# Query projection of the attention layer: from plain fp32 matmuls to split hi/lo matmuls with packed inputs

## The chip, the cores and the metric

The kernel runs on all 8 cores of one Trainium2 chip as one program per core, each on its own data. The metric is device time in microseconds (us) of the slowest core.

## What is computed

One inference step of a two-layer streaming encoder over 1024 channels: a gated linear attention (GLA) layer with a SwiGLU, then shared keys and values for a chunk-band attention layer with a SwiGLU. The change concerns the queries of the second layer:

```python
hn = _rmsnorm(h, norm_mix[l])
q = (hn @ w_q).reshape(B, T, ATT_HEADS, ATT_DH)      # w_q: 1024 x 1024
s = jnp.einsum('bqhd,bkhd->bhqk', q, k, preferred_element_type=jnp.float32)
s = s * (ATT_DH ** -0.5) + bias[None]
p = jax.nn.softmax(s, axis=-1)
```

Each core has 144 query rows (16 of a running stream, 128 of its own part of the prompt) and 656 rows for keys and values.

## The kernel before

The program is five phases (PHASES): prefix, GLA, the tail of layer 0, attention, the tail of layer 1. Weights arrive in units of 128 x 1024 floats (512 KB) in a fixed order (ATT_UNITS: 8 key units, 8 value units in pairs, 8 query units, one for each pair of heads). There are two ways to use a unit.

The split way (Weights.fetch first branch, round, lower, ready; function features L285 to L297, rows L310 to L319 for the values; all matmuls stand at lines L220 to L222 in product): SyncE (SP) loads the unit into a ring of 4 raw slots (L135), ScalarE (ACT) rounds it to an fp32r copy w_hi (L152), GpSimd (POOL) writes the remainder w_lo (L158), again rings of 4. The activations have a hi and a lo part too, and TensorE (PE) does three fp32r matmuls for each of the 8 slices of 128 channels: hi with hi, w_lo with x_hi, w_hi with x_lo. A slot of the raw ring is free once POOL has lowered the unit 4 before; a slot of the hi and lo rings is free once the bank that the unit 4 before filled is full.

The plain way (the second branch of fetch, late_slot, plain; function plain_features L299 to L307, matmul L306): from unit PLAIN_FROM on, SP loads the unit and PE uses it as it is, in one fp32 matmul for a slice. The trace shows two records for each plain matmul. The late slots are 12: the 4 raw ones and 8 (w_late) which lie where w_hi and w_lo were. PLAIN_FROM is the first query unit, so the query projection and all of the last phase are plain.

In the attention phase PE goes through the list order: keys (kk), sums, values (kv, four groups q of six row tiles), then the eight query fills (kq 0 to 7), each into a PSUM bank of its own. Then follows a software pipeline over 18 items (16 heads, 2 stream groups): scores on PE (L1284, L1285), bias and row maximum on DVE (L1456), exponential on ACT (L1388), normalising on DVE (L1462, L1464), transposes on PE (L1305), a copy on ACT (L1398), values on PE (L1317). ACT casts weights at fixed places of its own program: more() at the first and last row tile of each group of values. DVE makes q_x (the normed input, 128 x 144 for each slice, L1435) after the last transposed norm factor, and moves each full query bank to qt with one tensor_scalar (L1439). POOL lowers all split units of the phase, and then makes the bias of each item (L1483) from the mask and a raw bias that SP loads. On SP's queue the order is: split units, the query units, mask (L1238), two raw biases (L1233), the key and value caches (L1241, L1242), and then for each further item its raw bias and one unit of the last phase; the raw bias of item n waits until POOL has made the bias of item n-2. PE's scores wait until the last 8 banks of the list are emptied.

Of the kernel before, what the change touches and what calls it, by code (L numbers as in the profile page):

```python
# [18 lines left out]
ALU = mybir.AluOpType  # L19
# [3 lines left out]
P = 128  # L23
D = 1024
DK = D // P
# [59 lines left out]
N_UNITS = STARTS[-1]  # L85


PLAIN_FROM = STARTS[3] + 2 * DK
LATE_RING = RAW_RING + 2 * W_RING


def f32(ap):
    return ap.bitcast(F32)
# [205 lines left out]
def plain_features(pe, c, u, key, x, cols, count=DK, ready=None):  # L299

    w = c.w.plain(pe, u)
    out = c.banks.open(pe, key)[:, :cols.stop - cols.start]
    for k in range(count):
        if ready:
            ready(k)
        m = pe.matmul(out, w[:, k * P:(k + 1) * P], x[:, k, cols], start=k == 0, stop=k == count - 1)  # L306
    return m.then_inc(c.banks.filled, 1)  # L307


def rows(pe, c, u, key, x_hi, x_lo, first, ready=None):  # L310
# [856 lines left out]
def attention(nc, c, a):  # L1167
# [14 lines left out]
    with semaphores(nc) as sem, ExitStack() as ctx:  # L1182
        place = c.scratch()
        rms, q_x, rms_rows = c.rms, place("k_q_x", [P, DK, LN]), place("k_rms_rows", [P, NT])
        v_s = place("k_v_s", [DEC_S, D])
        qt = place("k_qt", [P, PAIRS, LN])
        probs, pt = place("k_probs", [P, 2, KEYS]), place("k_pt", [P, 2, KT, P])
        top, total, rec = (place(f"k_{n}", [P, HEADS + GROUPS]) for n in ("top", "total", "rec"))
        place = c.region(c.b_at)
# [5 lines left out]
        mask, raw, bias = place("k_mask", [P, KEYS]), place("k_raw", [P, 2, KEYS]), place("k_bias", [P, 2, KEYS])  # L1195
        qz = place("k_qz", [P, PAIRS, 2 * DEC_S])
        names = ("q_done", "cache_in", "raw_in0", "raw_in1", "mask_in", "biased", "scored", "topped",
                 "exped", "inverse", "scaled", "turned", "pt_made", "mixed", "kept", "qz", "rms", "q_made")
        s = {n: sem(f"k_{n}") for n in names}
        raw_in = [s["raw_in0"], s["raw_in1"]]  # L1200
        block = ctx.enter_context(nc.Block())
# [19 lines left out]
        @block.sync  # L1221
        def _(sp):
            sp.dma_start(a["cache_k_out"][:CACHE - DEC_S], a["cache_k_rows"][DEC_S:]).then_inc(c.caches_sent, 16)
            sp.dma_start(a["cache_v_out"][:CACHE - DEC_S], a["cache_v_rows"][DEC_S:]).then_inc(c.caches_sent, 16)
            for u in range(STARTS[3] + RAW_RING, PLAIN_FROM + RAW_RING):
                c.w.fetch(sp, u)

            def fetch_bias(n):
                kind, h = ITEMS[n]
                if n >= 2:  # L1230
                    sp.wait_ge(s["biased"], n - 1)
                src = a["bias_own"][h] if kind == "own" else a["bias_stream"][h]
                sp.dma_start(raw[:, n % 2, :width(ITEMS[n])], src).then_inc(raw_in[n % 2], 16)  # L1233

            c.banks.full(sp, ("kv", 3, NT - 1))
            for u in range(PLAIN_FROM + RAW_RING, STARTS[4]):
                c.w.fetch(sp, u)
            sp.dma_start(mask, a["mask"]).then_inc(s["mask_in"], 16)  # L1238
            for n in range(2):
                fetch_bias(n)  # L1240
            sp.dma_start(kc, a["cache_kt"]).then_inc(s["cache_in"], 16)  # L1241
            sp.dma_start(vc, a["cache_v_rows"].rearrange("(i p) d -> p i d", p=P)).then_inc(s["cache_in"], 16)  # L1242
            for n in range(2, len(ITEMS)):
                fetch_bias(n)
                if n < 2 + LATE_RING:
                    c.w.fetch(sp, STARTS[4] + n - 2)
            for key in order:
                c.banks.taken(sp, key)
            sp.dma_start(a["k_late"], kt[:, :, LATE]).then_inc(c.caches_sent, 16)
            sp.dma_start(a["v_own"], v[:, KT - 1, :]).then_inc(c.caches_sent, 16)  # L1250
            sp.dma_start(a["cache_v_out"][CACHE - DEC_S:], v_s).then_inc(c.caches_sent, 16)
            sp.wait_ge(c.caches_sent, 5 * 16)

        @block.tensor
        def _(pe):
            for key in order:
                kind = key[0]
                if kind == "kk":
                    features(pe, c, U["att_k", key[1]], key, c.a_hi, c.a_lo, HALVES[key[2]])
                elif kind == "kv_sum":  # L1260
                    out = c.banks.open(pe, key)
                    pe.matmul(out[:, :HALF], c.ones, c.acc[:, HALVES[key[1]]]).then_inc(c.banks.filled, 1)
                elif kind == "rt":
                    pe.wait_ge(s["rms"], 2)
                    first, n, _ = TILES[key[1]]
                    out = c.banks.open(pe, key)
                    pe.transpose(out[:n, :P], rms[:, first:first + n], c.ident).then_inc(c.banks.filled, 1)
                elif kind == "kv":
                    rows(pe, c, U["att_v", key[1], 0], key, c.a_hi, c.a_lo, TILES[key[2]][0])
                else:  # L1270
                    plain_features(pe, c, U["att_q", key[1]], key, q_x, slice(0, LN), DK,
                                   (lambda k: pe.wait_ge(s["q_made"], k + 1)) if key[1] == 0 else None)
            for n in range(max(0, before - BANKS), before):
                pe.wait_ge(c.banks.emptied[n % BANKS], n // BANKS + 1)

# [79 lines left out]
        @block.scalar  # L1355
        def _(act):
            nxt = [STARTS[3] + AHEAD]

            def more():
                c.w.round(act, nxt[0])  # L1360
                nxt[0] += 1

            for key in order:
                kind = key[0]
                if kind == "kk":
                    if key[2] == 0:
                        more()
                elif kind == "kv_sum":
                    cols = HALVES[key[1]]
                    bank = c.banks.full(act, key)  # L1370
                    c.banks.done(act.activation(rms[:, cols], bank[:, :HALF], ACT.Sqrt, bias=c.eps, scale=1.0 / D), key)
                elif kind == "kv":
                    q, i = key[1:]
                    if i == 0:
                        more()
                    n = TILES[i][1]
                    bank = c.banks.full(act, key)
                    f = slice(q * GDV, (q + 1) * GDV)
                    c.banks.taken(act, ("rt", i))
                    c.banks.done(act.activation(v_s[:, f] if i == SAMPLE else v[:, i, f], bank[:n, :GDV], ACT.Copy,  # L1380
                                                scale=rms_rows[:n, i:i + 1]), key)
                    if i == NT - 1:
                        more()

            def exponential(n):
                w = width(ITEMS[n])
                act.wait_ge(s["topped"], n + 1)
                act.activation(probs[:, n % 2, :w], probs[:, n % 2, :w], ACT.Exp, scale=-1.0, bias=top[:, n:n + 1],  # L1388
                               accum_out=total[:, n:n + 1]).then_inc(s["exped"], 1)

            def keep_turned(n):
                w = width(ITEMS[n])
                act.wait_ge(s["turned"], n + 1)
                if n >= 2:
                    act.wait_ge(s["mixed"], n - 1 if n - 2 < HEADS else HEADS + 4 * (n - 1 - HEADS))
                flat = pt[:, n % 2].rearrange("p i t -> p (i t)")
                if w % P == 0:
                    act.copy(flat[:, :w], turn_bank[:, :w]).then_inc(s["pt_made"], 1)  # L1398
                else:
                    whole = w // P * P  # L1400
                    act.copy(flat[:, :whole], turn_bank[:, :whole])
                    act.copy(flat[:w - whole, whole:whole + P], turn_bank[:w - whole, whole:whole + P]
                             ).then_inc(s["pt_made"], 1)

            def round_outs(n):
                for x, count in outs_of(n):
                    act.wait_ge(s["mixed"], count)
                    for src, p, cols, r in out_places(x):
                        act.copy(att[r, p, cols], src).then_inc(s["kept"], 1)

            for n in range(len(ITEMS) + 2):
                if n < len(ITEMS):
                    exponential(n)
                if 1 <= n <= len(ITEMS):
                    keep_turned(n - 1)
                if n >= 2:
                    round_outs(n - 2)

        @block.vector
        def _(dve):  # L1420
# [13 lines left out]
            for k in range(DK):  # L1434
                dve.scalar_tensor_tensor(q_x[:, k, :], c.res[:, k, LATE], c.gains[:, G_MIX1, k:k + 1], rms[:, LATE],  # L1435
                                         ALU.mult, ALU.mult).then_inc(s["q_made"], 1)
            for p in range(PAIRS):
                bank = c.banks.full(dve, ("kq", p))
                c.banks.done(dve.tensor_scalar(qt[:, p, :], bank[:, :LN], -DH ** -0.5, None, ALU.mult), ("kq", p))  # L1439
            c.banks.full(dve, order[-1])  # L1440
            for p in range(PAIRS):
                c.banks.taken(dve, ("kq", p))
# [243 lines left out]
```

## Time and profile before

| | us |
|---|---|
| median of 3 runs | 1307.72 |
| lowest, highest run | 1305.46, 1369.5 |
| span of the profiled execution, slowest core (core 2) | 1305.7 |
| span of the quickest core in it (core 5) | 1293.0 |
| PE busy in it | 1253.6 (96%) |
| DVE, ACT, POOL busy in it | 418.9, 410.5, 354.2 |

The profile gives no other time of that execution than the span from its first instruction to its last. The lowest run is 0.2 us below that span and the median 2.0 us above. All times below are us from the start of the span of core 2, unless another core is named.

### The profile page before, as it was taken

How to read it: one execution, taken by the hardware profiler on the slowest of the kernel's cores; microseconds unless marked ns; L12 is line 12 of the kernel's file. 1: busy time of each engine (PE TensorE's matmuls, PEld its weight loads, DVE VectorE, ACT ScalarE, POOL GpSimd, SP SyncE). 2: the span in 40 equal slices, each digit the busy share in tenths (PEclk: the TensorE clock that was granted, in tenths of full speed). 3: DMA queues.
4: the chain of work that ended last, by engine and by line, in shares of the span. 5: the costliest groups of instructions: out<-in, count | busy, mean ns of one | idle time of the engine just before them, and what ended most of it. 6: DMA issues, size and time to landing. Idle time of an engine off the chain costs nothing. (4 is left out here: it accounts for less than half of the span.)

```text
span 1305.7 us, 20519 instructions; the slowest of 8 cores (1293.0 to 1305.7 us)
## 1 busy us (share of the span) xinstructions
PE 1253.6 (96%) x8593; PEld 1203.1 (92%) x8593; DVE 418.9 (32%) x777; ACT 410.5 (31%) x732; POOL 354.2 (27%) x168
## 2 busy tenths in 40 slices
PE   5996999999998999999999999999899999999997
PEld 5976999999998999999999999999899986799997
DVE  3381125252544463221222212237511014422213
ACT  4863353535323332211222212225312213420001
POOL 3544212121303333332333232324332104200000
PEclk9998999999998999999999999999899997989999
DMA  8403212120105322222222222222421157357882
GB/s 248 138 32 97 65 33 65 34 65 33 33 33 179 98 72 74 70 77 81 65 80 67 81 65 82 66 81 81 126 88 42 66 173 248 119 167 267 269 267 80
DMA packets 38042, 134.11 MB, mean 103 GB/s; under 512 B 4224, under 2 KB 6528, under 8 KB 37664
## 3 DMA queue, kind: packets, MB, share of 16 engines
q1 hardware_dynamic: 37952, 132.81, 32.2%
q8 instruction: 69, 1.13, 0.4%
q14 instruction: 21, 0.17, 0.0%
HBM read 129.97 MB, written 4.78 MB: 103 GB/s over the span
## 5 line engine op out<-in xcount | busy, mean ns | idle before, releaser
L158 POOL TENSOR_TENSOR w_lo<-w_raw,w_hi 128x1024 fp32r<-128x1024 f32 x130 | 311.6, 2400 | 700.8 <-ACT w_hi L152 700.6
L220 PE MATMUL ps<-a_hi,w_hi 128*128 128x328 f32 x1104 | 350.6, 318 | 12.1 <-PEq L106 12.1
L221 PE MATMUL ps<-a_hi,w_lo 128*128 128x328 f32 x1104 | 347.8, 315 | 0.0
L222 PE MATMUL ps<-a_lo,w_hi 128*128 128x328 f32 x1104 | 346.2, 314 | 0.0
L220 PEld LDWEIGHTS ps<-a_hi,w_hi 128*128 128x128 f32 x1104 | 209.5, 190 | 16.4 <-issue 15.7
L221 PEld LDWEIGHTS ps<-a_hi,w_lo 128*128 128x128 f32 x1104 | 209.7, 190 | 0.7
L222 PEld LDWEIGHTS ps<-a_lo,w_hi 128*128 128x128 f32 x1104 | 209.8, 190 | 0.0
L152 ACT CAST w_hi<-w_raw 128x1024 fp32r<-128x1024 f32 x130 | 135.0, 1043 | 179.3 <-PE ps L222 144.0
L220 PE MATMUL ps<-b_hi,w_hi 128*128 128x328 f32 (+1 forms) x520 | 167.3, 322 | 16.6 <-DVE b_lo L500 10.6
L221 PE MATMUL ps<-b_hi,w_lo 128*128 128x328 f32 (+1 forms) x520 | 165.8, 319 | 0.0
L222 PE MATMUL ps<-b_lo,w_hi 128*128 128x328 f32 (+1 forms) x520 | 164.8, 317 | 0.0
L220 PEld LDWEIGHTS ps<-b_hi,w_hi 128*128 128x128 f32 x520 | 99.5, 191 | 18.4 <-issue 11.0
L220 PE MATMUL ps<-w_hi,a_hi 128*128 128x256 f32 x384 | 109.1, 284 | 0.0
L222 PE MATMUL ps<-w_lo,a_hi 128*128 128x256 f32 x384 | 107.9, 281 | 0.0
L221 PE MATMUL ps<-w_hi,a_lo 128*128 128x256 f32 x384 | 107.8, 281 | 0.0
L1084 DVE TENSOR_TENSOR res<-res,ps 128x328 f32<-128x328 f32 (+1 forms) x96 | 41.2, 430 | 183.0 <-PE ps L222 114.3
L221 PEld LDWEIGHTS ps<-b_hi,w_lo 128*128 128x128 f32 x520 | 99.7, 192 | 0.2
L222 PEld LDWEIGHTS ps<-b_lo,w_hi 128*128 128x128 f32 x520 | 99.6, 191 | 0.0
L1063 ACT ACTIVATE f_silu<-f_silu 128x328 f32<-128x328 f32 (+1 forms) x66 | 28.0, 426 | 207.1 <-DVE f_silu L1132 207.0
L1138 DVE TENSOR_TENSOR f_hid<-ps,rms 128x328 f32<-128x328 f32 (+1 forms) x66 | 28.7, 435 | 145.1 <-PE ps L222 110.9
L220 PEld LDWEIGHTS ps<-w_hi,a_hi 128*128 128x128 f32 x384 | 72.3, 188 | 0.9 <-issue 0.9
L222 PEld LDWEIGHTS ps<-w_lo,a_hi 128*128 128x128 f32 x384 | 72.3, 188 | 0.0
(193 smaller groups left out, 1561.5 us busy)
## 6 DMA issues: line engine op xcount, KB each, us to landing
w_raw<-in_weights SPq DMA_DIRECT2D x158, 512.0 KB, 3.6
w_late<-in_weights SPq DMA_DIRECT2D x56, 512.0 KB, 4.8
k_raw<-in_bias_own SPq DMA_DIRECT2D x16, 320.0 KB, 3.6
res<-in_x_band SPq DMA_DIRECT2D x1, 2624.0 KB, 12.5
res<-in_x_band SPq DMA_DIRECT2D x4, 656.0 KB, 9.3
res<-in_x_prefix SPq DMA_DIRECT2D x4, 384.0 KB, 8.4
k_kc<-in_cache_kt SPq DMA_DIRECT2D x1, 1024.0 KB, 13.1
k_vc<-in_cache_v_rows SPq DMA_DIRECT2D x1, 1024.0 KB, 15.7
```

Of the source, the lines that this page charges most:

```text
L152: act.copy(self.hi[:, u % W_RING, :], self.raw[:, u % RAW_RING, :]).then_inc(self.rounded, 1)
L158: pool.tensor_tensor(self.lo[:, u % W_RING, :], self.raw[:, u % RAW_RING, :], f32(self.hi[:, u % W_RING, :]), ALU.subtract).then_inc(self. ...
L220: pe.matmul(out, w_hi, x_hi, start=first, stop=False)
L221: pe.matmul(out, w_lo, x_hi, start=False, stop=False)
L222: return pe.matmul(out, w_hi, x_lo, start=False, stop=last)
L1063: act.activation(s, s, ACT.Silu).then_inc(silued, 1)
L1084: c.banks.done(dve.tensor_tensor(c.res[:, d, parts[n]], c.res[:, d, parts[n]], bank[:, :width(n)], ALU.add), key)
L1138: c.banks.done(dve.tensor_tensor(h, bank[:, :width(n)], c.rms[:, parts[n]], ALU.mult), key)
```

## The change

The query projection uses the split way. PLAIN_FROM moves to the first unit of the last phase, so the eight query units are fetched into the raw ring, cast by ACT and lowered by POOL. While the last group of values is projected, ACT casts each slice of q_x to the hi half of a new tile q_both (128 x 288 for a slice) and DVE writes the remainder to its lo half. PE does two fp32r matmuls for each slice: w_hi with all 288 columns of q_both, and w_lo with the 144 hi columns, both into one bank, where the second adds to the first 144 columns. On exit ACT scales columns 144 to 287 to a tile q_low, and DVE adds them to the scaled first 144 and writes qt; the bank is free after that.

```diff
--- before.py
+++ after.py
@@ -85,7 +85,7 @@
 N_UNITS = STARTS[-1]
 
 
-PLAIN_FROM = STARTS[3] + 2 * DK
+PLAIN_FROM = STARTS[4]
 LATE_RING = RAW_RING + 2 * W_RING
 
 
@@ -305,6 +305,19 @@
             ready(k)
         m = pe.matmul(out, w[:, k * P:(k + 1) * P], x[:, k, cols], start=k == 0, stop=k == count - 1)
     return m.then_inc(c.banks.filled, 1)
+
+
+def packed_features(pe, c, u, key, x_both, ready=None):
+
+    hi, lo = c.w.ready(pe, u)
+    out = c.banks.open(pe, key)
+    for k in range(DK):
+        if ready:
+            ready(k)
+        s = slice(k * P, (k + 1) * P)
+        pe.matmul(out[:, :2 * LN], hi[:, s], x_both[:, k, :], start=k == 0, stop=False)
+        m = pe.matmul(out[:, :LN], lo[:, s], x_both[:, k, :LN], start=False, stop=k == DK - 1)
+    m.then_inc(c.banks.filled, 1)
 
 
 def rows(pe, c, u, key, x_hi, x_lo, first, ready=None):
@@ -1184,6 +1197,7 @@
         rms, q_x, rms_rows = c.rms, place("k_q_x", [P, DK, LN]), place("k_rms_rows", [P, NT])
         v_s = place("k_v_s", [DEC_S, D])
         qt = place("k_qt", [P, PAIRS, LN])
+        q_both, q_low = place("k_q_both", [P, DK, 2 * LN], F32R), place("k_q_low", [P, 2, LN])
         probs, pt = place("k_probs", [P, 2, KEYS]), place("k_pt", [P, 2, KT, P])
         top, total, rec = (place(f"k_{n}", [P, HEADS + GROUPS]) for n in ("top", "total", "rec"))
         place = c.region(c.b_at)
@@ -1195,7 +1209,7 @@
         mask, raw, bias = place("k_mask", [P, KEYS]), place("k_raw", [P, 2, KEYS]), place("k_bias", [P, 2, KEYS])
         qz = place("k_qz", [P, PAIRS, 2 * DEC_S])
         names = ("q_done", "cache_in", "raw_in0", "raw_in1", "mask_in", "biased", "scored", "topped",
-                 "exped", "inverse", "scaled", "turned", "pt_made", "mixed", "kept", "qz", "rms", "q_made")
+                 "exped", "inverse", "scaled", "turned", "pt_made", "mixed", "kept", "qz", "rms", "q_made", "q_hi", "q_lo", "q_low")
         s = {n: sem(f"k_{n}") for n in names}
         raw_in = [s["raw_in0"], s["raw_in1"]]
         block = ctx.enter_context(nc.Block())
@@ -1222,7 +1236,7 @@
         def _(sp):
             sp.dma_start(a["cache_k_out"][:CACHE - DEC_S], a["cache_k_rows"][DEC_S:]).then_inc(c.caches_sent, 16)
             sp.dma_start(a["cache_v_out"][:CACHE - DEC_S], a["cache_v_rows"][DEC_S:]).then_inc(c.caches_sent, 16)
-            for u in range(STARTS[3] + RAW_RING, PLAIN_FROM + RAW_RING):
+            for u in range(STARTS[3] + RAW_RING, STARTS[4]):
                 c.w.fetch(sp, u)
 
             def fetch_bias(n):
@@ -1233,8 +1247,6 @@
                 sp.dma_start(raw[:, n % 2, :width(ITEMS[n])], src).then_inc(raw_in[n % 2], 16)
 
             c.banks.full(sp, ("kv", 3, NT - 1))
-            for u in range(PLAIN_FROM + RAW_RING, STARTS[4]):
-                c.w.fetch(sp, u)
             sp.dma_start(mask, a["mask"]).then_inc(s["mask_in"], 16)
             for n in range(2):
                 fetch_bias(n)
@@ -1268,8 +1280,8 @@
                 elif kind == "kv":
                     rows(pe, c, U["att_v", key[1], 0], key, c.a_hi, c.a_lo, TILES[key[2]][0])
                 else:
-                    plain_features(pe, c, U["att_q", key[1]], key, q_x, slice(0, LN), DK,
-                                   (lambda k: pe.wait_ge(s["q_made"], k + 1)) if key[1] == 0 else None)
+                    packed_features(pe, c, U["att_q", key[1]], key, q_both,
+                                    (lambda k: pe.wait_ge(s["q_lo"], k + 1)) if key[1] == 0 else None)
             for n in range(max(0, before - BANKS), before):
                 pe.wait_ge(c.banks.emptied[n % BANKS], n // BANKS + 1)
 
@@ -1381,6 +1393,18 @@
                                                 scale=rms_rows[:n, i:i + 1]), key)
                     if i == NT - 1:
                         more()
+                    if q == 3 and i < 4:
+                        for k in (2 * i, 2 * i + 1):
+                            act.wait_ge(s["q_made"], k + 1)
+                            act.copy(q_both[:, k, :LN], q_x[:, k, :]).then_inc(s["q_hi"], 1)
+                elif kind == "kq":
+                    p = key[1]
+                    more()
+                    bank = c.banks.full(act, key)
+                    if p >= 2:
+                        c.banks.taken(act, ("kq", p - 2))
+                    act.activation(q_low[:, p % 2, :], bank[:, LN:2 * LN], ACT.Copy, scale=-DH ** -0.5
+                                   ).then_inc(s["q_low"], 1)
 
             def exponential(n):
                 w = width(ITEMS[n])
@@ -1434,9 +1458,15 @@
             for k in range(DK):
                 dve.scalar_tensor_tensor(q_x[:, k, :], c.res[:, k, LATE], c.gains[:, G_MIX1, k:k + 1], rms[:, LATE],
                                          ALU.mult, ALU.mult).then_inc(s["q_made"], 1)
+            for k in range(DK):
+                dve.wait_ge(s["q_hi"], k + 1)
+                dve.tensor_tensor(q_both[:, k, LN:], q_x[:, k, :], f32(q_both[:, k, :LN]), ALU.subtract
+                                  ).then_inc(s["q_lo"], 1)
             for p in range(PAIRS):
                 bank = c.banks.full(dve, ("kq", p))
-                c.banks.done(dve.tensor_scalar(qt[:, p, :], bank[:, :LN], -DH ** -0.5, None, ALU.mult), ("kq", p))
+                dve.wait_ge(s["q_low"], p + 1)
+                c.banks.done(dve.scalar_tensor_tensor(qt[:, p, :], bank[:, :LN], -DH ** -0.5, q_low[:, p % 2, :],
+                                                      ALU.mult, ALU.add), ("kq", p))
             c.banks.full(dve, order[-1])
             for p in range(PAIRS):
                 c.banks.taken(dve, ("kq", p))
```

What ACT's program has from the end of the values on, before (k_v and k_v_s are the values of one row tile, w_hi the rounded weights, k_probs the softmax):

```order
L1380 ACTIVATE k_v_s<-ps,k_rms_rows 16x256
L152 CAST w_hi<-w_raw 128x1024 x2
L1380 ACTIVATE k_v<-ps,k_rms_rows 128x256 x5
L1380 ACTIVATE k_v_s<-ps,k_rms_rows 16x256
L1380 ACTIVATE k_v<-ps,k_rms_rows 128x256 x5
L1380 ACTIVATE k_v_s<-ps,k_rms_rows 16x256
L1388 ACT_TABLE_LOAD
```

And with the change (k_q_low is the scaled lo half; x4 is four such instructions in a row):

```order
L1392 ACTIVATE k_v<-ps,k_rms_rows 128x256
L1392 ACTIVATE k_v_s<-ps,k_rms_rows 16x256
L152 CAST w_hi<-w_raw 128x1024 x2
L1406 ACTIVATE k_q_low<-ps 128x144
L152 CAST w_hi<-w_raw 128x1024
L1406 ACTIVATE k_q_low<-ps 128x144
L152 CAST w_hi<-w_raw 128x1024
L1406 ACTIVATE k_q_low<-ps 128x144
L152 CAST w_hi<-w_raw 128x1024
L1406 ACTIVATE k_q_low<-ps 128x144
L152 CAST w_hi<-w_raw 128x1024
L1406 ACTIVATE k_q_low<-ps 128x144 x4
```

Two casts stand between the last value tile and the first exit, and three more alternate with the exits; ahead of these rows stand two more casts where before had none after the third group of values, and four pairs of casts to k_q_both in the last group. The table load for the exponential comes after the eight exits, where it came right after the last value tile.

What SP's queue has around the mask, before:

```order
L135 DMA w_raw<-in_weights 128x1024 x12
L144 DMA w_raw<-in_weights 128x1024 x4
L144 DMA w_late<-in_weights 128x1024 x4
L1238 DMA k_mask<-in_mask 128x640
L1233 DMA k_raw<-in_bias_own 128x640 x2
L1241 DMA k_kc<-in_cache_kt 128x2048
L1242 DMA k_vc<-in_cache_v_rows 128x2x1024
L1233 DMA k_raw<-in_bias_own 128x640
L144 DMA w_late<-in_weights 128x1024
```

And with the change:

```order
L135 DMA w_raw<-in_weights 128x1024 x20
L1250 DMA k_mask<-in_mask 128x640
L1247 DMA k_raw<-in_bias_own 128x640 x2
L1253 DMA k_kc<-in_cache_kt 128x2048
L1254 DMA k_vc<-in_cache_v_rows 128x2x1024
L1247 DMA k_raw<-in_bias_own 128x640
L144 DMA w_raw<-in_weights 128x1024
```

All eight query units are now among the fetches that wait for POOL, so the mask, the biases and the caches stand behind the fetch of the last of them. Behind them, the units of the last phase start in the raw ring instead of in w_late.

## Rows read from the trace of the kernel before

**Rows 1.** The page's first line: span of the slowest core, and the range of all eight.
```profile
span 1305.7 us, 20519 instructions; the slowest of 8 cores (1293.0 to 1305.7 us)
```

**Rows 2.** Busy time by stage, core 2; busy (x instructions), granted clock, DMA share, GB/s.
```profile
1056.00:1073.00 17.00, 16.51 (x136) 16.32 (x136) 2.59 (x9) 1.75 (x2) 3.03 (x2) 1.00 0.83 245
1073.00:1100.00 27.00, 23.09 (x92) 15.62 (x91) 12.11 (x27) 8.84 (x19) 9.22 (x6) 0.68 0.76 260
```

**Rows 3.** Chain of waits that ended last, in order of time: start, length, what.
```profile
1170.77 125.45 PE ps L306 x1024
```

**Rows 4.** Timeline of PE: first queries, first scores, first transposes.
```profile
1056.46 0.78 PE L306 MATMUL ps<-k_q_x,w_raw 128*128 128x144 f32 x5
...
1072.80 1.14 PE L1284 MATMUL ps<-k_kt,k_qt 64*128 64x512 f32 x4 [0.49 <-DVE k_qt L1439]
...
1076.78 0.77 PE L1305 MATMUL ps<-consts,k_probs 128*128 128x128 f32 x5 [2.62 <-DVE k_probs L1464]
```

**Rows 5.** Tile k_q_x: ns min/median/max, first and last start of its last loads and matmuls.
```profile
L306 PEld LDWEIGHTS ps<-k_q_x,w_late x64: 190/190/190, 1064.2 to 1071.9; 128*128 128x128 f32 x64
L306 PE MATMUL ps<-k_q_x,w_late x64: 286/286/286, 1064.3 to 1072.0; 128*128 128x144 f32 x64
```

**Rows 6.** Timeline of PE: first and last of 34 fp32r matmuls with 256 columns.
```profile
1010.03 0.28 PE L220 MATMUL ps<-w_hi,a_hi 128*128 128x256 f32 x1
...
1013.92 0.28 PE L220 MATMUL ps<-w_hi,a_hi 128*128 128x256 f32 x1
```

**Rows 7.** Weight loads for narrow matmuls, 4 in a row; the clock there.
```profile
1138.38 0.52 PEld L1327 LDWEIGHTS ps<-k_pt,k_vc 128*128 128x128 f32 x4
```
```profile
1136.00:1139.00 3.00, 2.87 (x22) 2.47 (x20) 0.25 (x1) 1.51 (x8) 0.00 (x0) 1.00 0.00 0
```

**Rows 8.** Timeline of POOL and ACT: cast and lowering of a unit; pairs between value groups; biases.
```profile
959.17 1.05 ACT L152 CAST w_hi<-w_raw 128x1024 fp32r<-128x1024 f32 x1 [6.16 <-PE ps L222]
...
960.30 2.39 POOL L158 TENSOR_TENSOR w_lo<-w_raw,w_hi 128x1024 fp32r<-128x1024 f32 x1 [4.83 <-ACT w_hi L152]
...
1024.11 4.75 POOL L158 TENSOR_TENSOR w_lo<-w_raw,w_hi 128x1024 fp32r<-128x1024 f32 x2 [12.27 <-ACT w_hi L152]
1069.56 3.03 POOL L1483 TENSOR_TENSOR k_bias<-k_mask,k_raw 128x640 f32<-128x640 f32 x2 [40.70 <-DMA k_raw<-in_bias_own]
1078.57 1.53 POOL L1483 TENSOR_TENSOR k_bias<-k_mask,k_raw 128x640 f32<-128x640 f32 x1 [5.98 <-DMA k_raw<-in_bias_own]
```

**Rows 9.** Timeline of ACT: last value tile, table load; a 128-column exit.
```profile
1056.66 0.46 ACT L1380 ACTIVATE k_v_s<-ps,k_rms_rows 16x256 f32<-16x256 f32 x1 [2.37 <-PE ps L222]
1057.15 1.28 ACT L1388 ACT_TABLE_LOAD   x1
...
1090.21 0.27 ACT L1409 COPY att<-ps 128x128 f32<-128x128 f32 x1 [1.22 <-PE ps L1317]
```

**Rows 10.** Timeline of DVE: last query exit; first and third item.
```profile
1072.34 0.31 DVE L1439 TENSOR_SCALAR k_qt<-ps 128x144 f32<-128x144 f32 x1 [1.65 <-PE ps L306]
...
1074.15 0.82 DVE L1456 CUSTOM_DVE_ANT_0 k_probs<-ps,k_bias 128x640 f32<-128x640 f32 x1 [0.50 <-PE ps L1285]
...
1080.37 0.81 DVE L1456 CUSTOM_DVE_ANT_0 k_probs<-ps,k_bias 128x640 f32<-128x640 f32 x1
```

**Rows 11.** SP's queue in order of time; DMA issues with KB and us to landing.
```profile
1059.98 1.20 SPq L1233 DMA_DIRECT2D k_raw<-in_bias_own  x2
...
1071.12 0.33 SPq L1233 DMA_DIRECT2D k_raw<-in_bias_own  x1
```
```profile
w_raw<-in_weights SPq DMA_DIRECT2D x158, 512.0 KB, 3.6
```

**Rows 12.** Tile att: first plain matmul of the last phase, on core 2, then core 3.
```profile
L306 PE MATMUL ps<-att,w_late x64: 286/286/577, 1148.1 to 1158.5; 128*128 128x144 f32 x64
```
```profile
L306 PE MATMUL ps<-att,w_late x64: 286/286/577, 1136.9 to 1146.6; 128*128 128x144 f32 x64
```

**Rows 13.** Tile k_q_x on core 3: its first query matmul.
```profile
L306 PE MATMUL ps<-k_q_x,w_raw x64: 285/286/286, 1050.9 to 1058.6; 128*128 128x144 f32 x64
```

## The prediction

> **What bounds the kernel now.** I read the page's first line: the slowest of the eight cores, core 2, spans 1305.7 us and the quickest 1293.0 [rows 1]. The reader should see that cores with the same program differ by almost 13 us, which is more than most edits of one stage are worth. Then the stages of core 2: in the stretch of the query projection PE is busy 16.51 of 17.00 us at full clock, and DVE, ACT and POOL only 2.59, 1.75 and 3.03 us [rows 2]. After it, from 1073 to 1100, PE's clock is 0.68 on average [rows 2]. The end of the kernel is a chain of plain matmuls on PE, 1024 records in 125.45 us [rows 3], which nothing in the change touches. So what counts is how much later or sooner PE comes out of the query projection, and how the attention that follows takes it. The timeline shows both edges: the first query matmul starts at 1056.46, the first scores at 1072.80 after a wait of 0.49 us for the last exit to qt on DVE, and the first transposes at 1076.78 after 2.62 us of waiting for the softmax [rows 4].
>
> **PE's own work.** Before: 64 plain matmuls of 144 columns, two records each. The last record starts at 1072.0 [rows 5], so 127 intervals take 15.54 us, 0.122 us a record, 0.245 a slice, 1.96 us a unit of 8 slices. Removed in all: 15.7 us.
> Added: 64 pairs. The part with 288 columns: an fp32r matmul of 256 columns starts every 3.89/33 = 0.118 us [rows 6]; by columns that is 0.133 for 288. The part with 144 columns has no row of its own kind. By columns alone it would be 0.066. But it needs 128 x 128 new weights, and where the moving side is narrow, the loads set the pace: four loads for matmuls of 32 columns take 0.52 us, and as one lasts 0.19 (190 ns for a load of 128 columns) [rows 5], the three intervals are (0.52 - 0.19)/3 = 0.11 each, at granted clock 1.00 [rows 7]. I take 0.11. A slice is then 0.133 + 0.11 = 0.243, a unit 1.95 us. That is what a plain unit costs: on PE the change is worth 0.1 us. Lower bound 0.199 a slice, 1.59 us a unit. Upper bound: the 144 columns cost what a plain matmul of that width costs, 0.245, so 0.378 a slice and 3.02 a unit.
> The Trainium skill, "TensorE: Matmul & The Clock Gate", section "Back-to-back issue gap", has N/2.4 + 2.5 ns for an isolated gap: 62.5 ns for 144 columns and 122.5 for 288, an estimate of 1.48 us a unit. The same page, section "LDWEIGHTS (loading the stationary operand)", has the number of columns over 1.2 ns, 107 ns for 128. The trace agrees with the second, at 0.11 between loads, and by that the first rule is not reached. By either, the next part decides the sum, and only its last unit is shorter by the first.
>
> **The weights' path.** This is new on PE's path. A unit needs one cast on ACT, 1.05 us, and one lowering on POOL, 2.39 us, which starts 0.08 after the cast ends; two in a row take 4.75, so 2.38 each [rows 8]. POOL needs more per unit than PE (1.95), so once PE has used what was made ahead, it goes at POOL's pace.
> What is made ahead: the casts of query units 0 and 1 stand after the third group of values, and the two lowerings there land as the pair at 1024.11 did one group of values (17 us) earlier, at about 1041 to 1046. They are ready. The cast of unit 2 stands after the last value tile, and cannot be earlier, since its slot is that of a value unit still in use. That tile's exit ends at 1056.66 + 0.46 = 1057.12 [rows 9]. Cast to 1058.17, POOL from 1058.25. Six lowerings at 2.38 end at 1060.63, 1063.0, 1065.4, 1067.8, 1070.1 and 1072.5. PE does units 0 and 1 until 1056.46 + 3.9 = 1060.4, waits 0.3 us for unit 2, and then 0.43 us before each further one. Unit 7 starts at 1072.5, where before it started at 1056.46 + 7 x 1.96 = 1070.2: +2.3 us. Its own length adds nothing.
> Does anything upstream of POOL come later still? The raw slot of unit 6 is refilled when unit 2 is lowered, at 1060.63, plus 3.6 us to land [rows 11] makes 1064.2, cast until 1065.3, needed at 1067.8. Unit 7: 1063.0 + 3.6, cast until 1067.7, needed at 1070.1. Both have 2.4 us to spare. The cast of unit 4 waits until PE has filled the first query bank, at about 1058.6, and is needed at 1063. Were these covers gone, each microsecond of lateness would be one at the end.
>
> **Inputs and exits.** The eight casts of q_x to the hi half (ACT, some 0.3 us each, two for each of four row tiles) lie in ACT's idle time of 2.37 us before each value exit [rows 9]; the eight subtractions on DVE lie where DVE has nothing else from 993 on. PE needs both at 1056. I cost them at nothing.
> An exit was one DVE instruction of 0.31 us [rows 10]. It is now one on ACT, then one on DVE. For ACT the nearest row is an exit of 128 columns, 0.27 us [rows 9], so 0.3, and 0.1 for the second hand-over and a slightly longer DVE instruction: +0.4 us on the last unit; the seven others are beside POOL's pace. Bounds 0.3 and 0.8, the last if ACT is held by something. The table load of 1.28 us [rows 9] moves from 1057 to behind the last exit on ACT, about 1075.0 to 1076.3. The first exponential was wanted when the first row maximum was done, at 1074.15 + 0.82 = 1075.0 [rows 10], now about 1077.7. It is hidden with 1.4 us to spare.
>
> **SP's queue and the biases.** Mask, raw biases and caches now stand behind the fetch of unit 7, which waits for POOL until 1063.0; the first raw bias was issued at 1059.98 [rows 11] and is now at about 1064. It took until 1069.56, 9.6 us, with four units of 512 KB ahead of it [rows 8, 11]; now one is. Even with 9.6 it lands at 1073.6, just after POOL is through with the lowerings at 1072.5, so the first bias is made by 1075.1. It is wanted when scores are there: 1074.15 before [rows 10], +2.7 now, 1076.9. Covered by 1.8 us. The third raw bias is issued when the first bias is made: 1071.12 before, 1074.1 to 1075.1 now; it was 7.5 us on its way to 1078.57 [rows 8, 11], and DVE used the bias at 1080.37 [rows 10]. At the same 7.5 it would be 1 us late; with less traffic ahead it is in time. I take 0, bounds 0 and 1. The units of the last phase keep their pace (one behind each bias), twelve ahead as before.
>
> **Sum.** Against the profiled execution: 2.3 (POOL's pace) + 0.0 (PE's own work) + 0.4 (exit) + 0 (biases) = +2.7 us, 1308.4 of span. The median of the runs is 2.0 above that span and the lowest run 0.2 below it; in the middle of the two the forecast is 1309.4 us.
>
> **Rivals.**
> The low matmul runs at the plain price. The columns are 144, under every fp32r width that the trace has, and no row excludes it. PE is then the bound at 3.02 us a unit: 64 x (0.378 - 0.245) = 8.5, plus 0.4 for the exit, +8.9 us, 1315.6. It decides from 0.165 us for the 144 columns on, where a unit of PE passes 2.38. For it: nothing measured; against it: that 256 and 144 columns differ in nothing else.
> PE's clock falls during the projection. PE now waits 0.43 of every 2.38 us, and on core 2 the clock was down after waits of 0.49 and 2.62 us [rows 2, 4]. At half clock matmul records take 577 against 286 ns [rows 12], so a unit is up to 3.9 us, six units lose up to 6 x (3.9 - 2.38) = 9.1 us: 1318.5. Against: 82% busy with no wait over half a microsecond.
> Faster than before: the clock of the attention. From first query to first matmul of the last phase core 2 takes 1148.1 - 1056.46 = 91.6 us, core 3 1136.9 - 1050.9 = 86.0 [rows 4, 12, 13]; the difference is how long the half clock lasts after the first softmax wait. All of the change's cost lies ahead of that wait and moves it. If the slowest core gets the short stretch, it is 5.6 us less, less 2.7 more: -2.9, about 1303.8. Equally the quickest core can get the long one, so for the slowest of eight this is mostly luck.
> By columns alone (0.066 us for the low matmul) only the last unit is shorter, by 0.36 us, and the sum +2.3: that is inside the forecast.
>
> **How the numbers follow.** Forecast 0.62, plain price 0.14, fallen clock 0.07, faster 0.17. The forecast's own spread is 4 us either way from the clock stretches, 1305 to 1313. The range takes in the faster rival and the plain price: 1303.5 to 1317. Faster or slower by over 2% (26 us, about what a measurement of this kernel can tell) is reached by no case: 0.01 and 0.02 for what I have not seen, 0.97 between.
>
> **What would show it.** In the new timeline: PE's first three query units without a gap over 0.5 us and then a start every 2.38 us, each waiting for POOL's w_lo; POOL at L158 without a pause from about 1058 to 1072; 0.11 us from a 144-column start to the next, 0.133 from a 288-column one; first scores 2.7 us later relative to the first query matmul than the 16.3 of before; table load off the path. Wrong would be: a unit of 3.0 us with POOL waiting (plain price), PEclk under 1 in the projection, POOL waiting for a cast that waits for a load, or PE waiting at the third scores for the bias.

## The result, and the profile after

| | before | changed |
|---|---|---|
| median of 20 runs | 1305.75 us | 1311.12 us |
| lowest run | 1304.18 us | 1305.87 us |
| span of the profiled execution, slowest core | 1305.7 us | 1309.5 us |

The ratio is 1.0028, with a 95% interval of 1.0019 to 1.0038: 3.7 us slower (0.0028 x 1306), between 2.5 and 5.0. In some executions the cores of one die (cores 0 to 3 or 4 to 7) show a lower granted clock and take longer; the medians in this table hold such executions, the ratios leave them out, as do the means of 1305.9 us before and 1309.6 us changed, and the means over cores further on leave out every die with a core under a mean clock of 0.968.

The page's first line and the row of the lowerings, changed kernel [rows 1]:

```profile
span 1309.5 us, 20580 instructions; the slowest of 8 cores (1296.0 to 1309.5 us)
...
L158 POOL TENSOR_TENSOR w_lo<-w_raw,w_hi 128x1024 fp32r<-128x1024 f32 x138 | 330.6, 2400 | 725.7 <-ACT w_hi L152 725.6
```

Eight lowerings more than the 130 of before. Busy time by stage on core 2, columns as in [rows 2]:

```profile
1056.00:1076.00 20.00, 17.55 (x136) 16.39 (x134) 2.36 (x8) 8.83 (x16) 17.19 (x8) 1.00 0.60 203
1076.00:1100.00 24.00, 20.61 (x71) 13.98 (x72) 10.83 (x23) 7.86 (x16) 7.71 (x5) 0.57 0.67 217
```

POOL is now busy for 17.19 of 20 us, and PE for less than it was. The timeline of PE on core 2: two slices in the second unit, then the starts of units 2 and 3, the first scores and the first transposes [rows 4]:

```profile
1058.59 0.34 PE L318 MATMUL ps<-k_q_both,w_hi 128*128 128x288 f32 x1
1058.77 0.23 PE L319 MATMUL ps<-k_q_both,w_lo 128*128 128x144 f32 x1
1058.84 0.34 PE L318 MATMUL ps<-k_q_both,w_hi 128*128 128x288 f32 x1
...
1060.57 0.40 PE L318 MATMUL ps<-k_q_both,w_hi 128*128 128x288 f32 x1
...
1062.92 0.40 PE L318 MATMUL ps<-k_q_both,w_hi 128*128 128x288 f32 x1 [0.18 <-POOL w_lo L158]
...
1075.93 1.14 PE L1296 MATMUL ps<-k_kt,k_qt 64*128 64x512 f32 x4 [0.88 <-DVE k_qt L1468]
...
1080.68 1.33 PE L1317 MATMUL ps<-consts,k_probs 128*128 128x128 f32 x5 [3.39 <-DVE k_probs L1494]
```

A slice takes 1058.84 - 1058.59 = 0.25 us (0.244 in the mean over the first two units), as a plain one did. From unit 2 on a unit starts every 2.35 us, released by POOL. PE's own work for a unit is 1.95 us, so it loses 0.40 us a unit; the 0.18 in the row is only what is left after the end that the profile models for the matmul before. The first query matmul is at 1056.45, as before; the first scores come 3.1 us later than the 1072.80 of before. POOL, and ACT's casts and last exit:

```profile
1041.11 4.83 POOL L158 TENSOR_TENSOR w_lo<-w_raw,w_hi 128x1024 fp32r<-128x1024 f32 x2 [12.27 <-ACT w_hi L152]
1058.13 11.79 POOL L158 TENSOR_TENSOR w_lo<-w_raw,w_hi 128x1024 fp32r<-128x1024 f32 x5 [12.18 <-ACT w_hi L152]
1070.45 2.38 POOL L158 TENSOR_TENSOR w_lo<-w_raw,w_hi 128x1024 fp32r<-128x1024 f32 x1 [0.53 <-ACT w_hi L152]
1072.78 3.07 POOL L1513 TENSOR_TENSOR k_bias<-k_mask,k_raw 128x640 f32<-128x640 f32 x2
```
```profile
1064.89 1.05 ACT L152 CAST w_hi<-w_raw 128x1024 fp32r<-128x1024 f32 x1 [1.82 <-DMA w_raw<-in_weights]
...
1069.33 1.05 ACT L152 CAST w_hi<-w_raw 128x1024 fp32r<-128x1024 f32 x1 [3.20 <-DMA w_raw<-in_weights]
...
1075.09 0.29 ACT L1406 ACTIVATE k_q_low<-ps 128x144 f32<-128x144 f32 x1 [2.62 <-PE ps L319]
1075.39 1.28 ACT L1412 ACT_TABLE_LOAD   x1
1078.15 0.83 ACT L1412 ACTIVATE k_probs<-k_probs,k_top 128x640 f32<-128x640 f32 x1 [1.47 <-DVE k_top L1486]
```

The pair for units 0 and 1 is done by 1046. Then POOL works through, but for 0.53 us before unit 7, whose cast waited for its load: the fetch before it on SP's queue and the mask at 1063.27 bracket its issue at 1063, so the load took about 6.3 us. The table load ends at 1076.67, and the exponential then still waits 1.47 us for the row maximum: it is hidden. On the other cores, first query matmul to first scores is 18.9 us on five, 19.0 and 19.3 on two, against 16.3 to 16.4 on all cores before. On all eight cores the granted clock is 1.00 throughout this stretch.

### The profile page after: what moved, and what is told of

Same layout as the page of the kernel before. It is cut to its first block and busy times, and to the rows that moved or that the text cites. A ratio compares the mean times of both kernels' runs of the same rounds, so it can differ in the third digit from the quotient of the medians.

```text
span 1309.5 us, 20580 instructions; the slowest of 8 cores (1296.0 to 1309.5 us)
## 1 busy us (share of the span) xinstructions
PE 1256.4 (96%) x8593; PEld 1204.3 (92%) x8593; DVE 423.6 (32%) x785; ACT 421.9 (32%) x756; POOL 373.3 (29%) x176
## 5 line engine op out<-in xcount | busy, mean ns | idle before, releaser
L158 POOL TENSOR_TENSOR w_lo<-w_raw,w_hi 128x1024 fp32r<-128x1024 f32 x138 | 330.6, 2400 | 725.7 <-ACT w_hi L152 725.6
L152 ACT CAST w_hi<-w_raw 128x1024 fp32r<-128x1024 f32 x138 | 143.1, 1044 | 184.0 <-PE ps L222 144.4
L220 PE MATMUL ps<-b_hi,w_hi 128*128 128x328 f32 (+1 forms) x520 | 167.4, 322 | 16.7 <-DVE b_lo L513 10.0
L1151 DVE TENSOR_TENSOR f_hid<-ps,rms 128x328 f32<-128x328 f32 (+1 forms) x66 | 28.7, 435 | 145.2 <-PE ps L222 111.0
```

The lines of the kernel that those rows point to most:

```text
L152: act.copy(self.hi[:, u % W_RING, :], self.raw[:, u % RAW_RING, :]).then_inc(self.rounded, 1)
L158: pool.tensor_tensor(self.lo[:, u % W_RING, :], self.raw[:, u % RAW_RING, :], f32(self.hi[:, u % W_RING, :]), ALU.subtract).then_inc(self. ...
L220: pe.matmul(out, w_hi, x_hi, start=first, stop=False)
L1151: c.banks.done(dve.tensor_tensor(h, bank[:, :width(n)], c.rms[:, parts[n]], ALU.mult), key)
```

## The experiments

The stage times below are read from each profile on all eight cores: "projection" is from the first query matmul to the first scores, "attention" from there to the first matmul of the last phase. Because the slowest of eight cores is a noisy number, I also give the mean span of a core, over all executions that were timed together, against the same mean of the kernel before. Its standard error takes the cores as independent.

| kernel | ratio to before, 95% | projection us | attention us, 8 cores' mean | mean core against before, us (standard error) |
|---|---|---|---|---|
| before | | 16.3 to 16.4 | 71.7 | |
| changed (first profile) | 1.0028, 1.0019 to 1.0038 | 18.9 to 19.5 | 72.5 | |
| e1 changed | 1.0021, 0.9978 to 1.0063 | 18.9 to 19.0 | 72.1 | +3.6 (0.5) |
| e2 lowering split | 0.9999, 0.9963 to 1.0034 | 16.5 to 16.6 | 70.8 | -0.1 (0.5) |
| e3 more lowering | 1.0105, 1.0027 to 1.0182 | 26.9 to 28.7 | 72.8 | +11.0 (1.0) |
| e4 before, late | 1.0019, 0.9985 to 1.0054 | 19.0 to 19.1 | 72.8 | +4.0 (0.4) |
| e7 before, filled | 0.9954, 0.9907 to 1.0000 | 16.3 to 16.4 | 69.4 | -2.8 (0.5) |
| e8 changed, filled | 0.9961, 0.9897 to 1.0026 | 18.9 to 19.9 | 68.9 | -0.4 (0.5) |
| e9 before, filled, again | 0.9993, 0.9944 to 1.0042 | 16.3 | 68.7 | -3.3 (0.5) |
| e10 lowering split, filled | 1.0008, 0.9950 to 1.0065 | 16.5 to 16.6 | 68.7 | -2.2 (0.6) |

My theory: POOL's lowering sets the pace of the projection, PE's own work costs what it did, and everything later only shifts. The rivals: ACT's queue sets the pace; or the waits that PE now has in the projection leave it at half clock for longer in the attention.

**The changed kernel again.**

> The changed kernel itself, beside the others of this group. Both theories: ratio to the kernel before 1.002 to 1.004, first query matmul to first scores 18.9 us on most cores (16.3 before), 19.3 to 19.5 where unit 7's load is late. First scores to first matmul of the last phase: 70 or 76 us by core.

The projection came as written. The attention was 70.1 to 73.1 us, so the two values of the first profile, 70 and 76, were no rule. The ratio's interval in this group is too wide to decide anything alone.

**Taking POOL off the path (e2).**

```diff
+    def halve(self, dve, u):
+        dve.wait_ge(self.rounded, u + 1)
+        n = slice(UNIT_W // 2, UNIT_W)
+        dve.tensor_tensor(self.lo[:, u % W_RING, n], self.raw[:, u % RAW_RING, n], f32(self.hi[:, u % W_RING, n]),
+                          ALU.subtract).then_inc(self.halved, 1)
```

DVE runs this for query units 2 to 7, POOL's lowering of these units does only the first half, and PE waits for both.

> Query units 2 to 7 are lowered half by POOL and half by DVE. Theory POOL (its 2.36 us a unit sets the pace, PE itself costs what plain cost): PE runs through at 1.95 us a unit, first query matmul to first scores 16.7 to 17.0 us, only the exit's 0.4 us stays, ratio 1.0002 to 1.001. Rival ACT (casts and exits in its queue set the pace): still 18.5 to 19, ratio as the changed kernel. Rival clock (a restless PE in the projection lengthens the half clock afterwards): the ratio falls by more than the 2.1 us that the projection gains.

The timeline of PE and of DVE (core 0, where the first query matmul is at 1055.9):

```profile
1072.44 1.14 PE L1310 MATMUL ps<-k_kt,k_qt 64*128 64x512 f32 x4 [0.89 <-DVE k_qt L1486]
```
```profile
1057.50 0.69 DVE L170 TENSOR_TENSOR w_lo<-w_raw,w_hi 128x512 fp32r<-128x512 f32 x1 [5.86 <-ACT w_hi L157]
...
1061.74 1.55 DVE L170 TENSOR_TENSOR w_lo<-w_raw,w_hi 128x512 fp32r<-128x512 f32 x1
```

16.5 us: of the 2.6 us that the projection had lost, 0.2 are left, with the same casts on ACT and the same exits. The mean core is level with before. So it is POOL, not ACT, and the split form on PE itself costs nothing. I had expected 16.7 to 17.0 us. The exit does cost its 0.4 us (PE waits 0.89 us in place of 0.49 [rows 4]), but PE itself is through about 0.15 us sooner: from its first start to its last it takes 15.46 us in place of 15.54, and its last matmul, of 144 columns, lasts 0.23 us in place of 0.29.

**More of it (e3).** POOL does the first half of each of these six units twice.

```diff
+        if u >= STARTS[3] + 2 * DK + 2:
+            pool.tensor_tensor(self.lo[:, u % W_RING, :UNIT_W // 2], self.raw[:, u % RAW_RING, :UNIT_W // 2],
+                               f32(self.hi[:, u % W_RING, :UNIT_W // 2]), ALU.subtract).then_inc(self.again, 1)
+            pool.wait_ge(self.again, u - (STARTS[3] + 2 * DK + 1))
```

> POOL lowers the first half of query units 2 to 7 twice: 1.2 us more on POOL for each. Theory POOL: every bit of it shows, first query matmul to first scores 18.9 + 6 x 1.2 = 26.1 us, ratio 1.0028 + 7.2/1306 = 1.008 to 1.009. Rival ACT: less than half of it shows, under 22.5 us.

POOL on core 4, one unit and the start of the next:

```profile
1058.24 2.36 POOL L163 TENSOR_TENSOR w_lo<-w_raw,w_hi 128x1024 fp32r<-128x1024 f32 x1
1060.56 1.28 POOL L160 TENSOR_TENSOR w_lo<-w_raw,w_hi 128x512 fp32r<-128x512 f32 x1
1061.92 2.35 POOL L163 TENSOR_TENSOR w_lo<-w_raw,w_hi 128x1024 fp32r<-128x1024 f32 x1
```

A unit is 1061.92 - 1058.24 = 3.68 us, 1.32 more than 2.36 (with the wait on itself); six make 7.9, and 18.9 + 7.9 = 26.8. The forecast of 26.1 took 1.2 us a unit and was short. Here the rival of the fallen clock came true as well: on all eight cores the granted clock is down to 0.50 somewhere in the projection. What that costs depends on where. Core 4 has its full clock back for the last unit and takes 26.9 us, as the sum has it; core 1 gets it back late (27.4), cores 0 and 7 lose it only in the last 2 us (27.2 and 27.1), and cores 2, 3, 5 and 6, at 0.50 through their last 4 us, take 28.6 and 28.7. Core 2 from 1070 on, still in the projection:

```profile
1060.00:1070.00 10.00, 5.50 (x42) 4.99 (x41) 0.92 (x3) 2.97 (x5) 9.76 (x7) 1.00 0.79 272
1070.00:1082.00 12.00, 8.51 (x48) 7.88 (x48) 0.89 (x3) 1.23 (x4) 10.19 (x6) 0.73 0.57 169
```

**Only lateness (e4).** The kernel before, with 11 repeated slices on PE, their results unused.

```diff
+                    if key[1] == PAIRS - 1:
+                        w, spare = c.w.plain(pe, U["att_q", key[1]]), c.banks.open(pe, key)
+                        for i in range(11):
+                            k = i % DK
+                            pe.matmul(spare[:, 256:256 + LN], w[:, k * P:(k + 1) * P], q_x[:, k, :], start=True, stop=True)
```

> The kernel before with 11 plain slices repeated ahead of the last query unit: PE comes 2.7 us later out of the projection (19.0 us from first query matmul to first scores) without a single wait in it. Theory lateness (only the delay counts): ratio 1.0018 to 1.003, like the changed kernel, and first scores to last phase as in the kernel before, 70 to 75 us. Rival clock (waits in the projection and the longer wait before the first transposes add to the half clock): the ratio stays at 1.002 while the changed kernel of this group is above it by 0.001 or more.

Later by 2.7 us with PE never waiting, it costs as much as the change: mean core +4.0 (0.4) against +3.6 (0.5). The waits within the changed projection therefore add nothing that these runs can see. But both are about 1 us above the delay itself.

**What a slice costs PE (e5, e6).** In e5 the first matmul has only the 144 hi columns (and ACT reads these a second time in place of the lo half); in e6 the second has all 288.

```diff
-        pe.matmul(out[:, :2 * LN], hi[:, s], x_both[:, k, :], start=k == 0, stop=False)
+        pe.matmul(out[:, :LN], hi[:, s], x_both[:, k, :LN], start=k == 0, stop=False)
```

> Leaves out the product of w_hi with the lo half of the input: both matmuls of a slice have 144 columns. Read in query units 0 and 1, where nothing waits for POOL. Theory loads (two loads of 128 x 128 set the slice at 0.244 us): the slice stays at 0.24 us, 0.12 from start to start. Rival columns: 2 x 0.065 = 0.13 us.

> Adds the product of w_lo with the lo half: both matmuls of a slice have 288 columns. Theory loads: columns are then the longer of the two, 2 x 0.133 = 0.266 us a slice, 2.13 us a unit, still under POOL's 2.36, so first query matmul to first scores stays at 18.9 us. Rival, the 144 columns already cost more than their share (a dearer rate under 256 columns): the slice rises by less than 0.01 us or falls.

Core 6 of e5, then core 6 of e6, in the first unit:

```profile
1055.69 0.27 PE L319 MATMUL ps<-k_q_both,w_lo 128*128 128x144 f32 x1
1055.80 0.28 PE L318 MATMUL ps<-k_q_both,w_hi 128*128 128x144 f32 x1
1055.92 0.27 PE L319 MATMUL ps<-k_q_both,w_lo 128*128 128x144 f32 x1
```
```profile
1054.22 0.29 PE L318 MATMUL ps<-k_q_both,w_hi 128*128 128x288 f32 x1
1054.35 0.29 PE L319 MATMUL ps<-k_q_both,w_lo 128*128 128x288 f32 x1
1054.48 0.30 PE L318 MATMUL ps<-k_q_both,w_hi 128*128 128x288 f32 x1
```

Two of 144 take 0.11 each (0.222 a slice over the unit), two of 288 take 0.133 each (0.266), and one of each 0.244 = 0.133 + 0.111. So the three cases fit one rule: each matmul costs the longer of its load (0.11) and its columns. A matmul of 144 columns costs 0.11 and not the plain price of 0.245. That these 0.11 are the load rests on [rows 7], where matmuls of 32 columns come at the same distance; a dearer rate for columns that stays under 0.11 for 144 would not show. I had written 0.24 for e5, from a load of 0.12: the 0.11 of [rows 7] was right. In the changed kernel the starts are uneven (0.18 after the wide one, 0.065 after the narrow). That looks like a cheap narrow matmul, but two narrow ones in a row, in e5, cost 0.11 each. The Trainium skill, "TensorE: Matmul & The Clock Gate", section "LDWEIGHTS (loading the stationary operand)", has the number of columns over 1.2 ns, an estimate of 107 ns for 128 columns. The trace agrees within 4%, at 0.111 us. e6's projection is 19.1 to 19.2, not 18.9: I forgot that the last unit, 0.18 us longer, stands behind POOL's last lowering.
e5 showed more: on six cores its projection took 21.9 to 22.3 us, although PE has less to do; on cores 5 and 7 it took 18.7 and 18.6. Core 6, by stretches of 4 us:

```profile
1062.00:1066.00 4.00, 3.68 (x32) 3.54 (x32) 0.57 (x2) 1.24 (x2) 4.00 (x2) 1.00 0.76 253
1066.00:1070.00 4.00, 3.68 (x21) 3.54 (x21) 0.31 (x1) 1.52 (x3) 3.87 (x3) 0.64 1.00 278
1070.00:1074.00 4.00, 4.00 (x21) 4.00 (x20) 0.61 (x2) 0.29 (x1) 4.00 (x3) 0.50 1.00 407
```

The clock falls to half in the middle of the projection (1.2 GHz, granted 0.50), with narrow matmuls and waits of 0.3 to 0.4 us at each unit. On cores 5 and 7, with the same matmuls and waits, it stays at 1.00. In the changed kernel it stayed at 1.00 on all cores, but there the matmuls are wider and the waits shorter too (0.18 us). Which of the two matters is not separated.

**The softmax wait (e7 to e9, e12).** PE gets 10 (in e8: 13) matmuls in its first softmax wait, result unused.

```diff
+                if n == 1:
+                    for i in range(10):
+                        pe.matmul(ps[:, 7, :P], c.ident, kt[:, 0, :P])
```

> The kernel before with 10 plain matmuls of 128 columns (2.3 us, result unused) on PE between the second scores and the first transposes, where it waits 2.6 us. Theory: the spread of the attention between cores is the stretch at half clock that follows this wait; filled, it is gone on all cores, first scores to last phase 67 to 70 us on all cores, ratio 0.996 to 0.999. Rival (the half clock comes from something else, or from the later wait at the stream items): 70 to 75 as before, ratio 0.999 to 1.001.

> The same in the changed kernel with 13 such matmuls (3.0 us). Theory: as e7, and the changed kernel's delay of 2.6 us stays: ratio above e7's by 0.002. Rival: the change's cost came through the clock of the attention: e8 is like e7 within 0.0005.

> The kernel before with PE's first softmax wait filled, once more. Theory clock: first scores to last phase 68 to 72 us by core, no score pair at half clock at the start, ratio 0.993 to 0.999. Rival luck (the gain of the first time was a draw): ratio 0.999 to 1.001 and score pairs at half clock.

PE on core 2 of e7, and its stages; beside them the stretch from 1073 to 1100 of before, at 0.68 [rows 2]:

```profile
1074.02 2.50 PE L1336 MATMUL ps<-k_kt,consts 128*128 128x128 f32 x20
1076.71 0.77 PE L1305 MATMUL ps<-consts,k_probs 128*128 128x128 f32 x5 [0.20 <-DVE k_probs L1467]
1077.41 1.12 PE L1284 MATMUL ps<-k_kt,k_qt 64*128 64x512 f32 x2
```
```profile
1076.00:1090.00 14.00, 12.38 (x72) 8.44 (x71) 6.67 (x19) 6.16 (x13) 6.16 (x4) 1.00 0.84 284
```

The wait is 0.20 us in place of 2.62, and on core 2 the clock stays whole. Single cores are still longer, above the 70 that I had expected for e7: its cores 0 and 7 with 71.8 and 72.1 us, and core 5 of e9 with 71.3. On just these three the clock still fell within 20 us behind the first transposes; core 0 of e7:

```profile
1077.00:1087.00 10.00, 8.12 (x33) 5.50 (x33) 5.42 (x11) 3.00 (x6) 4.50 (x3) 0.75 0.91 292
```

The other 13 cores of the two runs, at 1.00 for the 20 us behind the first transposes, take 67.4 to 69.4 us. The attention is 69.4 and 68.7 us on the mean core in place of 71.7, the mean core's span 2.8 and 3.3 us shorter, five to six standard errors. In e8 the same, with the projection's 2.6 us kept: its mean core is 2.4 us (0.6) above e7's. So the cost of the change does not come through the clock; the rival falls. The 19.9 us of e8 is its core 0 alone, where POOL pauses 1.00 us before unit 7. The ratios of the slowest core leave more open: 0.9954 and 0.9993 reach 1.0000 or pass it, and e8's 0.9961 can't be told from either. A third try alone:

> The kernel before with the first softmax wait filled, by itself, since two tries gave 0.9954 and 0.9993 with intervals of 0.01. Theory clock: the profile shows 68 to 72 us again from first scores to last phase, and the ratio is 0.996 to 0.998, as 2.5 to 3 us of about 1305 should give. Rival: the slowest core is late through the stages ahead of the attention, and the gain does not show in the slowest: 0.999 to 1.001.

It gave no ratio. In the profile the attention is 66.2 to 70.2 us, and the mean core is 2.1 us (1.4) below that of the kernel before. That this version beats both kernels is shown for the mean core (0.2%), and only likely for the slowest.

**Both edits (e10), and the caches (e11).**

> The changed kernel with the lowering split between POOL and DVE, and the first softmax wait filled. Theory: the two edits add, 16.5 us from first query matmul to first scores and 68 to 72 from there to the last phase, so the same as e9 within 0.001: the split form of the projection is worth nothing either way once POOL is off its path. Rival: with PE's own slice at 0.244 us but exits on two engines it stays 0.001 or more above e9.

The stage times came as written. The mean core is 1.2 us (0.7) above e9's, which the runs can't tell from nothing.

e11 moves the two cache loads of the changed kernel behind the fetches of the ninth item.

> The changed kernel with the two cache loads (2 MB) issued at the ninth item in place of right behind unit 7. Theory: the load of unit 7 on core 2 of the changed kernel, 6.3 us where the page has 3.7 as median, was late through these loads; without them POOL has no pause before unit 7 on any core, and no core is above 19.0 us from first query matmul to first scores. Rival: the load is late through the other cores' traffic of the same kind, and pauses of 0.3 to 0.5 us stay on some cores.

POOL has no pause on any core, and the projection is 18.9 to 19.0. But in e1, with the caches where they were, it was 18.9 to 19.0 too, and in e8, with the caches there as well, one core paused 1.00 us. So the late load of unit 7 comes and goes, and what makes it late stays open. The attention was 74.3 us on the mean core of e11, the longest of all; one profile does not say why.

## Why the prediction was right, and where it was off

- **PE's own work**, forecast at nothing: measured 0.244 us a slice against 0.243 forecast and 0.245 before. e5 and e6 show the two parts as the step had them, and exclude the plain price. The sign that the prediction named missed: the starts are 0.18 and 0.065 us apart, not 0.133 and 0.11; only their sum is as forecast.
- **POOL's pace**, the largest term, forecast +2.3 us from 2.38 a unit: POOL took 2.36, and unit 7 on core 2 started at 1072.9 against 1072.5 forecast (1072.4 without the pause of the next step). e2 removes the term, e3 adds to it.
- **What feeds POOL**: here a step missed. "Both have 2.4 us to spare" priced unit 7's load at the median of 3.6 us in the profile before. On core 2 it took 6.3, used up the cover and cost 0.53 us; most cores had no pause. Mask, biases and caches are issued right behind this load, but e11 does not show them to be the cause.
- **Exit**, forecast +0.4: on core 2 PE waits 0.88 us for the last exit in place of 0.49. Right, with the table load hidden by 1.47 us where 1.4 was forecast.
- **Biases**, forecast 0: POOL makes the first at 1072.78 without waiting for a load, and the third is done at 1080.28, well before the third item on DVE.
- **Sum**: +2.7 forecast, +2.6 on most cores, +3.1 on core 2, up to the first scores. The whole kernel is 3.7 us slower (2.5 to 5.0) by the ratio and the mean core 3.6. Forecast were 1309.4 us (the middle of 1308.2 and 1310.4 is 1309.3), in a range of 1303.5 to 1317; the median of 20 is 1311.1 and the mean given with the ratio 1309.6. The remaining 1 us lies after the first scores; e4 has it too, so it would belong to any delay there, but with standard errors of 0.4 and 0.5 it is not sure that it exists. Part of it may be the meeting of DVE and POOL described in the last section; that can't be e4's part.
- **Rivals**: the plain price is excluded. The fallen clock did not happen (1.00 on all eight cores), but e3 and e5 show it one step away, on all eight cores and on six. "Faster through the attention's clock" was a matter of luck, as said: the attention of single cores varies from 70.2 to 76.2 us in one profile of the changed kernel and from 70.1 to 73.1 in the next. e7 shows the mechanism behind it.

## What to carry to other kernels

When weights are prepared on chip by other engines, count the time of the slowest preparer for a unit against TensorE's time for a unit; every unit beyond those made ahead goes at the slower of the two. In a matmul with fresh 128 x 128 fp32r weights, columns up to about 240 are free by estimate (0.11 us of load at 0.46 ns a column; measured were 144, 256 and 288). So packing two narrow inputs side by side is right: w_hi is loaded once for both. It gains nothing over the plain form here, because w_hi and w_lo are still two loads for a slice, as many as the two records of a plain matmul have. A cover that is worked out from a median can be used up by a single load: 6.3 us where the median was 3.6.

## What was not expected of the hardware

- DVE and POOL hold each other up. Half a unit takes POOL 1.28 us by itself (e3). In e2, on core 0, with DVE at the other half, POOL took 6.89/4 = 1.72 us each:

```profile
1057.55 6.89 POOL L164 TENSOR_TENSOR w_lo<-w_raw,w_hi 128x512 fp32r<-128x512 f32 x4 [12.19 <-ACT w_hi L157]
```

and DVE 0.69 us where it began 0.05 us ahead of POOL (1057.50), but 1.55 where POOL was at work already (1061.74). The normalising of a 128 x 640 tile, in the changed kernel beside POOL's third bias, and in the kernel before with POOL idle:

```profile
1079.30 1.33 DVE L1494 TENSOR_SCALAR k_probs<-k_probs,k_rec 128x640 f32<-128x640 f32 x1
```
```profile
1076.17 0.55 DVE L1464 TENSOR_SCALAR k_probs<-k_probs,k_rec 128x640 f32<-128x640 f32 x1
```

The difference, 0.78 us, is what PE's first softmax wait grew by on core 2, from 2.62 to 3.39 us. It is a matter of which cores the two instructions meet on, not of the change alone: the first normalising takes more than 0.55 us on four of eight cores before (up to 1.52 us, wait 3.59), on four in e4, on all eight in the changed kernel and on four in e1. The mean from first scores to first transposes is 4.30 us before, 4.22 in e4, 4.79 and 4.38 in the changed kernel and e1.
- The clock fell on six of eight cores with matmuls of 144 columns and waits of 0.3 to 0.4 us (e5), on core 6 behind a stretch in which PE was busy for 3.68 of 4.0 us. It held at 1.00 on all cores of the changed kernel, with 288 and 144 columns and waits of 0.18 us.
